# Attention filler in evenly mixed one-bank groups, half modulation pieces, 256-wide merge weights, and an output projection that begins with four tiles

### Which function is being tuned?

```python
# D_MODEL 2048, SEQ 2048, RNN_WIDTH 1024, 8 attention heads of 128, D_FF 6144
mod = silu(c) @ w_ada + b_ada                          # six parts of 2048 columns
shift1, scale1, gate1, shift2, scale2, gate2 = split(mod, 6)
h = rms_norm(x, g_norm1) * (1 + scale1) + shift1
x_rnn, gate_rnn, q, k, v, gm_rnn, gm_sb = split(h @ w_in)
hr = rg_lru(causal_depthwise_conv(x_rnn))
y_rnn = (gelu(gate_rnn) * hr) @ w_proj_rnn
# stick-breaking attention; per head, 128 queries at a time:
z = rms_norm(q) @ rms_norm(k).T * scale
log_keep = where(mask, log_sigmoid(-z), 0)
between = reverse_cumsum(log_keep) - log_keep
o = where(mask, exp(log_sigmoid(z) + between), 0) @ v
y_sb = o @ w_proj_sb
merged = sigmoid(gm_rnn) * y_rnn + sigmoid(gm_sb) * y_sb
x = x + gate1 * (merged @ w_out)
h2 = rms_norm(x, g_norm2) * (1 + scale2) + shift2
up_val, up_gate = split(h2 @ w_up)
x = x + gate2 * ((gelu(conv(up_gate)) * up_val) @ w_down)
```

### Which lines change?

1. `attention_order` makes the fillers anew. Within a head every kind is spread evenly over the head's fillers. v is in heads 0 and 1 (8 groups each); the modulation is 32 pieces of 256 columns in heads 2 to 7 (5, 5, 5, 5, 6, 6); the projection has 9 groups in each of heads 2 to 6 and 19 in head 7. What a unit gets follows from an estimate of its width.
2. The modulation pieces have two buffers of their own, and each reloads its own when its group has ended. The bias of the two gates is added here, on one row, and not later.
3. A q or k group is copied out of its bank by VectorE, which also squares it (ScalarE did); the norm's matmul follows 12 filler matmuls later, the scaling 22. A value tile's mask on VectorE now stands at the step before.
4. Of `tr_scr` the load of group k+2, not k+3, follows the store of group k.
5. Stage d takes `w_in` and `w_proj_sb` in 256 columns. The first `w_in` piece and the first quarter of `o_scr` load in stage c; two of four `w_out` pieces, the gate row and one tile of `x` load in stage d.
6. Stage e begins with a block of four tiles, then goes on by twos, with six buffers for rows of x. The bias loads of the gate rows in e and g and a no-operation in g go.

```diff
-            late.append([6, g])
+            late.append([12, g, "n"])
+            late.append([22, g, "s"])
+    def matmuls(kinds):
+        placed = sorted(((i + 0.5) / len(k) * (0.92 if k[0][0] == "qk" else 1.0), n, i, what) for n, k in enumerate(kinds) if k for i, what in enumerate(k))
+        found = []
+        for _, _, _, what in placed:
+            groups.append(what)
+            size.append(8 if what[0] == "proj" else 16)
+            found += [(len(groups) - 1, k, 256 if what[0] == "ada" else 512) for k in range(size[-1])]
+        return found
-    share = {0: 232, 1: 264, 2: 232, 3: 264, 4: 240, 5: 240, 6: 240, 7: 272}
+    share_v1 = (8, 8, 0, 0, 0, 0, 0, 0)
+    share_ada = (0, 0, 5, 5, 5, 5, 6, 6)
+    share_proj = (0, 0, 9, 9, 9, 9, 9, 19)
...
+        own = [4 * width(u) + 80 for u in here]
+        wish = [3 * (0.19 + 0.000675 * width(u)) for u in here]
+        each = (columns + sum(own)) / sum(wish)
...
+        wada = [A.alloc([128, 16, 256], BF16, off=R2 + 16384 + i * 8192) for i in range(2)]
# pool_c
-                elif what[0] == "ada" and what[1] < 15:
+                elif what[0] == "ada" and what[1] < 30:
+                    a = what[1] + 2
                     e.wait_ge(c_m, no[what] + 1)
-                    e.dma_start(out=wbig, in_=ada_src(*ada_rest[what[1] + 1])).then_inc(s_big, 16)
+                    e.dma_start(out=wada[a % 2], in_=ada_piece(a)).then_inc(s_wa[a], 16)
+            e.dma_start(out=wg[0], in_=kcp(t["w_in"][:, 7168:7168 + 256])).then_inc(s_wg[0], 16)
# act_c
-                        e.activation(out=r_sq[m % 2], in_=bank(5 + g % 2), func=AF.Square).then_inc(c_sq, 1)
# dve_c, group
+                    e.tensor_copy(out=r_q[m % 2], in_=src).then_inc(c_free, 1)
+                    e.wait_ge(c_free, g + 1)
+                    if m:
+                        e.wait_ge(c_ss, m)
+                    e.tensor_tensor(out=r_sq, in0=r_q[m % 2], in1=r_q[m % 2], op=ALU.mult).then_inc(c_sq, 1)
# sp_c
-                        if k + 3 < 64:
-                            load_tr(k + 3)
+                        if 3 <= k + 2 < 64:
+                            load_tr(k + 2)
# pool_d
-                e.dma_start(out=wg[k % 3], in_=kcp(t["w_in"][:, 7168 + oc * 128:7168 + (oc + 1) * 128])).then_inc(s_wg[k], 16)
+            for n in range(16):
+                load(n)
+                if n in (10, 12):
+                    load_wout((n - 10) // 2)
+            e.wait_ge(d_g, 32)
+            load_wout(2)
+            load_wout(3)
# stage e
+        eblocks = [[0, 1, 2, 3]] + [[2 * p, 2 * p + 1] for p in range(2, 8)]
+        eseq = [(tt, cb) for bl in eblocks for cb in range(4) for tt in bl]
```

More of the change, by code:

```diff
@@ L72, in attention_order @@
     size = []
[L74 to L80, removed]
     steps = []
@@ L86, in tick @@
             x[0] -= n
-        while late and late[0][0] <= 0:
-            steps.append(("n", late.pop(0)[1]))
+        while late and min(late)[0] <= 0:
+            x = min(late)
+            late.remove(x)
+            steps.append((x[2], x[1]))
     def emit(g, k):
@@ L94, in emit @@
             steps.append(("m", g, k, k + 1))
+        tick(1)
         if k + 1 == size[g] and groups[g][0] == "qk":
-            late.append([6, g])
[L97 to L123, removed]
+            late.append([12, g, "n"])
+            late.append([22, g, "s"])
@@ new lines, in matmuls, with qk @@
+    def matmuls(kinds):
[6 more added lines that the diff above has]
+        return found
+    def qk(h):
+        return [("qk", h, j, tb) for tb in range(4) for j in range(2)]
@@ L143, in attention_order @@
[L143 to L167, removed]
-    tick(100)
+    for g, k, _ in matmuls([qk(0)]):
+        emit(g, k)
+    tick(100)
+    proj = [("proj", oc, tb) for oc in range(16) for tb in range(4)]
+    ada = [("ada", a) for a in range(32)]
+    v1 = [("v1", tt) for tt in range(16)]
+    share_v1 = (8, 8, 0, 0, 0, 0, 0, 0)
+    share_ada = (0, 0, 5, 5, 5, 5, 6, 6)
+    share_proj = (0, 0, 9, 9, 9, 9, 9, 19)
+    for h in range(8):
+        mine = [qk(h + 1) if h < 7 else []]
+        for rest, share in ((v1, share_v1), (ada, share_ada), (proj, share_proj)):
+            mine.append(rest[:share[h]])
+            del rest[:share[h]]
+        todo = matmuls(mine)
+        here = units[40 * h:40 * h + 40]
+        columns = sum(n for _, _, n in todo)
+        own = [4 * width(u) + 80 for u in here]
+        wish = [3 * (0.19 + 0.000675 * width(u)) for u in here]
+        each = (columns + sum(own)) / sum(wish)
+        at = 0
+        owed = 0.0
+        for n, u in enumerate(here):
+            i = 40 * h + n
+            fill = each * wish[n] - own[n]
+            for part in range(2):
+                if part == 0:
+                    steps.append(("z", i))
+                elif i > 0:
+                    steps.append(("w", i - 1))
+                owed += fill / 2
+                while owed > 0 and at < len(todo):
+                    emit(*todo[at][:2])
+                    owed -= todo[at][2]
+                    at += 1
+            if i >= 2:
+                steps.append(("o", i - 2))
+        while at < len(todo):
+            emit(*todo[at][:2])
+            at += 1
+        tick(100)
@@ L610, in build_nc, with ada_piece @@
         end_of_chain = {ch: max(i for i in range(len(units)) if chain_no[i] == ch) for ch in range(32)}
-        def n_row_users(k):
-            return k, sum(1 for g in gate_rows if g < k)
+        def ada_piece(a):
+            seg, b = ada_rest[a]
+            return kcp(t["w_ada"][:, seg * D + b * 256: seg * D + (b + 1) * 256])
         def pool_c(e):
@@ L740, in act_c @@
             for step in order:
[L741 to L747, removed]
-                        e.activation(out=r_sq[m % 2], in_=bank(5 + g % 2), func=AF.Square).then_inc(c_sq, 1)
-                elif step[0] == "n":
+                if step[0] == "n":
                     m = norm_no[step[1]]
                     e.wait_ge(c_ss, m + 1)
[L752 to L755, removed]
+                    if m:
+                        e.wait_ge(c_qs, m)
+                    e.activation(out=r_ln, in_=bank(7), func=AF.Ln, scale=1.0 / 128, bias=EPS).then_inc(c_ln, 1)
                     e.wait_ge(c_ln, m + 1)
-                    e.activation(out=r_ln[m % 2], in_=r_ln[m % 2], func=AF.Exp, scale=-0.5).then_inc(c_rs, 1)
+                    e.activation(out=r_ln, in_=r_ln, func=AF.Exp, scale=-0.5).then_inc(c_rs, 1)
                 elif step[0] == "z":
@@ new lines, in group @@
+                    if what[1] in gate_rows:
+                        r = gate_rows.index(what[1])
+                        e.wait_ge(s_brow, 16 * (r + 1))
+                        if r:
+                            e.wait_ge(s_row, 16 * r)
+                        e.tensor_tensor(out=row[0:1, :], in0=ps_t[0:1, 5 + g % 2, 0:256], in1=brow[0:1, :], op=ALU.add).then_inc(c_free, 1)
+                        e.wait_ge(c_free, g + 1)
+                        e.tensor_scalar(out=row[0:1, :], in0=row[0:1, :], scalar1=0.5 if seg == 2 else 1.0, scalar2=None, op0=ALU.mult).then_inc(c_rw, 1)
+                    else:
+                        tmp = row.rearrange("p (a n) -> p a n", n=128)
+                        n = what[1] - 8
+                        e.wait_ge(s_row, 16 * 8)
+                        if n:
+                            e.wait_ge(c_adm, n)
+                        e.tensor_tensor(out=tmp, in0=src[:, 0:256].rearrange("p (a n) -> p a n", n=128), in1=ident_bc[:, 0:2, :], op=ALU.mult).then_inc(c_free, 1)
+                        e.wait_ge(c_free, g + 1)
+                        e.tensor_reduce(out=modcols[seg][:, b * 2:(b + 1) * 2], in_=tmp, op=ALU.add, axis=mybir.AxisListType.X).then_inc(c_adm, 1)
@@ L821, in dve_c, with mask_sp @@
+            def mask_sp(i):
+                if i < 320 and diag[i]:
+                    e.wait_ge(c_SP, i + 1)
+                    e.tensor_tensor(out=r_SP[i % 3][:, 0:128], in0=r_SP[i % 3][:, 0:128], in1=maskub, op=ALU.mult).then_inc(c_mSP, 1)
             for step in order:
@@ L929, in pool_d, with load @@
         def pool_d(e):
-            c_over(e)
-            for k, (h, oc) in enumerate(seq3):
-                if k >= 3:
-                    e.wait_ge(d_g, k - 2)
-                e.dma_start(out=wg[k % 3], in_=kcp(t["w_in"][:, 7168 + oc * 128:7168 + (oc + 1) * 128])).then_inc(s_wg[k], 16)
-                if k >= 3:
-                    e.wait_ge(d_p, k - 2)
-                e.dma_start(out=wp[k % 3], in_=kcp(t["w_proj_sb"][:, oc * 128:(oc + 1) * 128])).then_inc(s_wp[k], 16)
+            def load(n):
+                c0 = n % 8 * 256
+                if n >= 2:
+                    e.wait_ge(d_g, 2 * n - 2)
+                if n:
+                    e.dma_start(out=wg[n % 2], in_=kcp(t["w_in"][:, 7168 + c0:7168 + c0 + 256])).then_inc(s_wg[n], 16)
+                if n >= 2:
+                    e.wait_ge(d_p, 2 * n - 2)
```

(118 more changed lines are left out.)

274 lines of the change are left out of this document (122 added, 152 removed).

### What did one profiled run look like?

How to read it: one execution, slowest core, us unless ns; L and a number is a source line. 1 busy time by engine, 2 the same in 40 slices (tenths; PEclk the granted TensorE clock), 3 DMA queues, 4 the chain that set the end, 5 groups by cost and what they waited for, 6 DMA issues and landing times.

```text
span 4420.5 us, 51235 instructions; the slowest of 8 cores (4365.4 to 4420.5 us)
## 1 busy us (share of the span) xinstructions
PE 3912.4 (89%) x18144; PEld 1758.7 (40%) x18144; DVE 1278.3 (29%) x1835; ACT 1174.4 (27%) x1721; POOL 298.2 (7%) x308
## 2 busy tenths in 40 slices
PE   2599998889766663999799999999999998999999
PEld 1244443334322221444344444444444443444444
DVE  1333332333322220222354333333333332111011
ACT  3433333768655531110133111111111110000000
POOL 1000000000000000111000000000000001011010
PEclk8799999999988886999899999999999999999999
DMA  9986633332476577999932333333333334979772
GB/s 204 143 96 75 74 58 40 43 58 41 73 115 109 99 133 133 120 128 130 204 139 75 53 53 53 53 53 53 53 53 53 53 62 96 172 140 202 154 137 54
DMA packets 514932, 423.82 MB, mean 96 GB/s; under 512 B 226296, under 2 KB 457976, under 8 KB 508288
## 3 DMA queue, kind: packets, MB, share of 16 engines
q0 software_dynamic: 427008, 218.65, 41.4%
q1 hardware_dynamic: 59840, 166.25, 12.2%
q10 hardware_dynamic: 27840, 35.66, 2.6%
HBM read 548.94 MB, written 90.19 MB: 145 GB/s over the span
## 4 chain that ended last, share of the span: by engine, by line
PE 78%; DMA 11%; ACT 3%; issue 3%; another core or an unknown queue 2%; DVE 1%; ACTq 1%; SPq 0%; DVEq 0%; POOL 0%; POOLq 0%; PEldq 0%
PE ps L220 55%; PE ps L1329 13%; DMA arena<-w_ada 6%; PE ps L683 6%; DMA t_scr<-arena 2%; DMA arena<-w_down 1%; PE ps L718 1%; PE ps L706 1%; PE ps L733 1%; PE ps L715 1%; DMA arena<-w_in 1%; ACT arena L764 1%; DMA out<-arena 1%; ACT arena L748 0%
## 5 line engine op out<-in xcount | busy, mean ns | idle before, releaser
L220 PE MATMUL ps<-arena 128*128 128x512 bf16 x11136 | 2444.5, 383 | 185.6 <-DMA arena<-w_ada 107.5
L220 PEld LDWEIGHTS ps<-arena 128*128 128x128 bf16 x11136 | 1095.9, 99 | 1521.8 <-issue 234.3
L683 PE MATMUL ps<-arena 128*128 128x512 bf16 x2048 | 577.1, 393 | 159.0 <-DMA arena<-w_ada 125.5
L1329 PE MATMUL ps<-arena 128*128 128x512 bf16 x3072 | 672.9, 381 | 31.1 <-DMA arena<-w_down 21.2
L1329 PEld LDWEIGHTS ps<-arena 128*128 128x128 bf16 x3072 | 300.9, 98 | 403.1 <-issue 50.7
L683 PEld LDWEIGHTS ps<-arena 128*128 128x128 bf16 x2048 | 201.5, 100 | 386.2 <-issue 202.8
L1229 ACT ACTIVATE arena<-arena 128x1024 f32<-128x1024 f32 x96 | 110.2, 1148 | 665.3 <-DVE arena L1249 665.3
L1249 DVE SCALAR_TENSOR_TENSOR arena<-arena 128x1024 f32<-128x1024 f32 x192 | 246.6, 1284 | 21.1 <-DVE arena L1246 1.4
L1225 ACT ACTIVATE arena<-ps 128x1024 f32<-128x1024 f32 x96 | 98.4, 1025 | 442.0 <-PE ps L220 442.0
L764 ACT ACTIVATE arena<-ps 128x512 f32<-128x512 f32 (+2 forms) x320 | 169.6, 530 | 170.9 <-PE ps L706 168.4
L1373 DVE TENSOR_TENSOR arena<-ps,arena 128x512 f32<-128x512 f32 x64 | 43.9, 686 | 580.5 <-PE ps L1329 544.1
(11 more groups left out here) (118 smaller groups left out, 1717.9 us busy)
## 6 DMA issues: line engine op xcount, KB each, us to landing
arena<-w_ada POOLq DMA_DIRECT2D x24, 2048.0 KB, 23.9
arena<-w_up POOLq DMA_DIRECT2D x48, 1024.0 KB, 14.1
arena<-w_down POOLq DMA_DIRECT2D x96, 512.0 KB, 13.5
arena<-w_in POOLq DMA_DIRECT2D x80, 512.0 KB, 10.0
arena<-x SPq DMA_DIRECT2D x32, 1024.0 KB, 13.3
act_scr<-arena SPq DMA_DIRECT2D x48, 384.0 KB, 3.0
arena<-act_scr ACTq DMA_DIRECT2D x12, 1536.0 KB, 33.8
tr_scr<-arena SPq DMA_DIRECT2D x32, 512.0 KB, 3.8
```

The costliest lines, as they stand in the source:

```text
L220: ins = e.matmul(out_ap, lhsT=lhs(k), rhs=rhs(k), start=(k == 0), stop=(k == n - 1))
L683: ins = e.matmul(dst, lhsT=lhs, rhs=rhs, start=(kc == 0), stop=(kc == gsize[g] - 1))
L1329: ins = e.matmul(bank((i % 2) * 4 + tt), lhsT=act_slots[T % 2][:, kc, tt * 128:(tt + 1) * 128], rhs=wd[k_load % NWD][:, k, :], start=(kc = ...
```

### How fast was the old version?

| what | value |
|---|---|
| median time | 4397.72 us (4390.11 to 4408.45) |
| profiled execution, its own time | 4422.48 us |
| its span (slowest core) | 4420.5 us; cores 4365.4 to 4420.5 |
| TensorE busy | 3912.4 us, 89% |
| VectorE busy / ScalarE busy | 1278.3 us, 29% / 1174.4 us, 27% |
| attention stage, about 739 to 1753 us | 1014 us, TensorE busy 733.92 us |
| merge, about 1753 to 2110 us | 357 us, TensorE busy 340.93 us |

### What happened to the run time?

The kernel now needs 3.8% less time.

| what | before | after |
|---|---|---|
| median time | 4397.27 us (4390.11 to 4408.45) | 4226.23 us (4223.22 to 4255.65) |
| ratio to before | | 0.9624, 95% interval 0.9576 to 0.9671 |
| profiled execution, its own time | 4422.48 us | 4224.36 us |
| span of the slowest core | 4420.5 us (core 7) | 4222.8 us (core 3) |
| cores, fastest to slowest | 4365.4 to 4420.5 us | 4171.1 to 4222.8 us |

The kernel is 171 us faster, less than the 278 us forecast and outside the range.

The account below looks back on a forecast made before the run. TensorE was taken to bound the kernel, but stage order and loads the attention stage. 4398 less 246 (attention) less 47 (early loads) gave 4105, plus 15 for new waits: 4120 us, range 4050 to 4215 us.

Parts of the forecast that it names:

- The wait for modulation weights goes: Attention stage: two buffers and pieces spread over six heads take away the fillers' 125.5 us wait for modulation weights.
- The projection groups, spread, free VectorE: Attention stage: projection groups are spread too; their loads of tr_scr had held VectorE for 70.1 and 106.0 us.
- The strongest counter-case: Attention chain: 64 projection groups each hold VectorE 6.8 us, adding 435 us, about 4555 us; chance of slower 0.03.
- 15 us for new short waits at a single buffer of projection weights: Attention stage: 15 us added where a single buffer of projection weights meets its next group.
- The whole stage at the rate of an early stretch, 246 us less: Attention stage: 3265 matmuls at 4.25 per us, the 750 to 900 us rate, take 768 us instead of 1014.
- The sum: Whole kernel: 4398 - 246 - 47 = 4105 us, plus 15 us for new short waits, 4120 us.
- window of 1014 us: Attention stage before the change: its length, with TensorE busy 733.92 us, from which 246 us were to go.
- 33.7 us of waiting for w_in: Start of the merge before the change: its wait, of which early loads should take about 27 us.
- another 27 us: Start of the merge: the part of its 33.7 us wait for w_in that early loads should take.
- The clock follows the idling: Attention stage: idle time also costs TensorE clock, averaging 0.88 there against 1.00 in the early stretch.
- 47 us at the starts of the merge and the output projection: Early loads take about 27 of 33.7 us waiting for w_in and 20 of 31.3 us for w_out.
- Later stages unchanged: Stages after the output projection's start: they keep their work, so no time was taken off for them.

### Why the direction was right and the size was not

The main cause of the measured gain is the attention stage: it ended 124 us earlier (1706.8 to 1582.4 us, median of four cores), of 171 us in all. TensorE's wait for modulation weights fell there from 99 to 130 us to 5 to 10 us on those cores, VectorE's wait for the recurrent branch's gates (tr_scr) from 128 to 166 us to 7 to 14 us, and TensorE's waits for VectorE within the attention chain from 61 to 70 us to 12 to 17 us. All of the change but the second modulation buffer ended attention 55 us earlier than before, and that buffer, added last, brought the other 69 of the 124 us. The main cause of the shortfall is the wait for the projection weights, which have one buffer: it grew from 14 to 23 us to 96 to 103 us on those cores, and with a second buffer for them the kernel took 4148.35 us, 78 to 99 us less.

- **The wait for modulation weights goes: right, but for more reasons than the buffers.** The forecast named two buffers and the spreading over six heads. With the spreading and one buffer of half size the wait was 78 to 85 us and attention ended 69 us later than with two, yet 55 us earlier than before the change. With half pieces and two buffers alone, in the old bunched order, the wait halved to 45 to 63 us and the time did not fall at all (4411.64 us; the kernel before 4393.72 to 4405.47 us beside it), as TensorE then waited longer for VectorE (77 to 91 us within the attention chain). The even order is what lets the buffers pay. The squares moved from ScalarE to VectorE, the later norm matmuls and the earlier mask came with the even order, and no run took them apart.
- **The projection groups, spread, free VectorE: right.** The strongest counter-case, that each of 64 groups would hold VectorE by 6.8 us, did not come: with a group every 12 us or so (an estimate: nine in a head of some 104 us) both the store and the next load fit between. With the four groups of a piece back to back, loads ordered as in the change, VectorE's wait came back at 89 to 111 us, and TensorE's waits for VectorE within the attention chain at 69 to 72 us on cores 0 to 3.
- **15 us for new short waits at a single buffer of projection weights: the step that failed.** The mechanism was named and its size was wrong: TensorE waited 103 us in 12 places on core 3 (96 to 103 us on cores 0 to 3, 14 to 23 us before). A second buffer took the wait away, ended attention 87 us earlier, and was worth 78 us by plain times and 99 us by the ratios (0.9624 to 0.9399), most of the 106 us by which the forecast of 4120 us was short. A load of such a piece lands in 12.8 us (6.2 to 20.1) on core 3. In the kernel before it landed in 5.3 us from 750 to 900 us, where no modulation piece was in flight; that the modulation pieces of 1024 KB beside it now slow it is likely, but no run shows it alone. From the end of one piece's use to the next piece's first matmul the even order leaves some 4 us (an estimate: the landing of 12.8 us less the mean wait of 8.6 us). With the four groups of a piece in a burst, and one buffer, the wait fell to 24 to 29 us.
- **The whole stage at the rate of an early stretch, 246 us less: nearly reached, but only without that wait.** The forecast's 4.25 matmuls per us counted the old matmuls; as modulation matmuls became narrower and more, the same columns at the same pace would be 4.5 per us (an estimate: 4.25 times the 3589 recorded after over the 3387 before, core 1). The stage ran at 4.2 over its whole length, at 4.7 before the first projection group and at 4.3 from 1050 to 1330 us with projection and modulation groups. With the second projection buffer it was 4.6 over the stage and 5.1 in that stretch, and attention ended 212 us earlier than before the change.
- **The sum counts part of one wait twice.** The 246 us came from a window of 1014 us, 739 to 1753 us on core 7, but on that core the last value matmul started at 1730.3 us and the merge's first matmul at 1764.4 us. So some 23 of the 33.7 us of waiting for w_in lay inside the 246 us, and another 27 us were taken off for the same wait: 16 us more than it had. Of the 246 us, only some 223 us could come from attention itself, and between its end and the output projection's last multiply the sum so promised 70 us (23 and 47), where the trace gave 42.
- **The clock follows the idling: right.** On core 1 the granted clock of the stage was 0.91 before, 0.93 after, and 0.96 with the second projection buffer; from 1050 to 1330 us the second buffer took it from 0.95 to 1.00, the upper of the two levels (1.2 and 2.4 GHz) all the time. By the Trainium skill (TensorE: Matmul & The Clock Gate, HAM oscillation) waits for data between bursts of matmuls send the array back to its lower clock; the trace agrees, and the waits for projection weights, up to 17.2 us each on that core, are of that sort.
- **47 us at the starts of the merge and the output projection: near in sum by luck, not in its parts.** The trace shows 42 us, as two misses cancel. The two starts gave 66 us, but the merge grew from 316.5 to 345.9 us: on core 3 its first w_proj_sb piece came 14.1 us late, and with two w_out pieces of 2048 KB between its own weights it waited 14.8 us for w_in. With all loads late again the merge took 316.5 us; with only w_out late, some 330 us, and the whole kernel as long as the change (4223.11 against 4226.23 us). About 25 of the 42 us remain with all loads late, so they come from the rest (such as the four first tiles and the bias loads left out), which no run took apart.
- **Later stages unchanged: nearly.** The down projection became 10 us shorter, of which 8.1 us were waits for VectorE.

The merge's wider weights by themselves brought it nothing: at 256 columns with late loads it took 317 us on core 1 at a DMA share of 0.79, at 128 columns 317 us at 0.98. TensorE was busy in all of it both times. The Trainium skill (DMA: Bandwidth & Descriptors, Specifications) puts the smallest transfer that runs at line rate at 512 B. The share agrees: packets under 512 B fell from 226296 to 127696 over the kernel, and 0.98 of the DMA engines' time moved 125 GB/s before where 0.79 moved 130 GB/s with the wider pieces. But the DMA engines were not what that stage waited for.

### What carries over to other kernels?

When work is spread evenly to hide one load, look at every single-buffered operand in the mix: its slack is now one spacing, and it must be longer than the landing time that the new traffic gives, not the old one. Don't take the rate of a clean stretch for a stage that has more kinds of work; take out the waits one by one and ask of each what the new order does to its distance. An early load for the next stage can cost the current one what it brings if both use the same queue: the merge was 16 us shorter with w_out late, and the kernel no slower.

### What did the runs show of the hardware that was not expected?

- The landing time of a small load depended on what was in flight beside it. A projection piece of 256 KB took 7.4 to 10.3 us in the median on cores 0 to 3 before the change, 11.6 to 12.8 us after it, and 6.7 to 8.3 us with its groups in bursts; the 12.8 us are hardly less than a modulation piece of 1024 KB took on the same core (13.9 us). When the stage was denser, with a second projection buffer, the DMA share from 1050 to 1330 us on core 1 rose from 0.79 to 0.97 and the small piece took 16.5 instead of 14.1 us.
- Whole w_ada pieces of 2048 KB landed in 20.3 us in the median (core 7 before, from 1200 us on), half pieces in 13.9 us (core 3 after): half the bytes is two thirds of the time.
- A wait of TensorE for a load moved readily to VectorE's queue. With half pieces and two buffers in the old order the wait for w_ada halved, TensorE's waits for VectorE grew, and the time did not fall; with the projection groups in bursts the wait for their weights fell by some 70 us, TensorE's waits for VectorE in the attention chain rose by some 55 us, and attention ended only 16 us earlier.
